# Hybrid mixer layer on eight cores: the head norm centred and gated on DVE, scaled by the root on Pool

### What does this kernel compute?

```python
def _normalize(xf):
    mu = jnp.mean(xf, -1, keepdims=True)
    var = jnp.mean(jnp.square(xf - mu), -1, keepdims=True)
    return (xf - mu) * lax.rsqrt(var + EPS)

def head_norm(y, g):
    B, L, W = y.shape
    yf = _normalize(y.astype(jnp.float32).reshape(B, L, W // NORM_HEAD, NORM_HEAD))   # 128 per head
    return (yf.reshape(B, L, W) * g).astype(y.dtype)

def mixer_out(y_a, h_b, o_pre, norm_g, w_out):
    y = head_norm(jnp.concatenate([y_a, h_b], -1), norm_g)
    y = jnp.concatenate([y[..., :GMLP_W], y[..., GMLP_W:] * jax.nn.sigmoid(o_pre)], -1)
    return jnp.einsum('blw,wd->bld', y, w_out)
...
        hb, o_pre, _ = mlstm_branch(px[..., 2 * GMLP_W:], *mparams, ctx_state)
        x = layer_norm(ALPHA * x + g1 * mixer_out(ya, hb, o_pre, mix_norm_g[l], w_out[l]), ln1_g[l], ln1_b[l])
        f_x = conv_ffn(x * (1 + sc2) + sh2, w_up[l], ffn_conv_w[l], ffn_conv_b[l], w_down[l], rows)
```

### What does the change do?

On ACT the four operations that normalized h (one a head) are gone, and on DVE the shift that fed them. DVE instead does four operations a tile of the form (h - mean) * o, in place, once the moments are there and o has landed; it does not wait for the root. Pool's operation reads the result and multiplies by the reciprocal root, broadcast over each head's columns, in place of multiplying by o; it waits for DVE's operation and for the root.

```diff
-    nmh = sb("nmh", [128, 8])
...
-    s_hsh = sem("h_shift")
-    s_hn = sem("h_normed")
+    s_hg = sem("h_centred_gated")
...
-        def h_norm(c):
-            act.wait_ge(s_hsh, c + 1)
-            for h in range(4):
-                n, t = 4 * (c % 2) + h, Hq[c % 2][:, h * 128:(h + 1) * 128]
-                ins = act.activation(out=t, in_=t, func=AF.Identity, bias=nmh[:, n:n + 1], scale=rstd[:, n:n + 1])
-            ins.then_inc(s_hn, 1)
-
...
         for p in range(NT + 4):
-            if 0 <= p - 1 < NT:
-                h_norm(p - 1)
             if 0 <= p - 2 < NT:
                 yT_ev(p - 2)
...
-        def h_shift(c):
-            dve.wait_ge(s_hrs, c + 1)
-            if c >= 2:
-                dve.wait_ge(s_hn, c - 1)
-            n = 4 * (c % 2)
-            dve.scalar_tensor_tensor(out=nmh[:, n:n + 4], in0=mv[:, n:n + 4, 0], scalar=-1.0, in1=rstd[:, n:n + 4], op0=ALU.mult, op1=ALU.mult).then_inc(s_hsh, 1)
+        def h_center(c):
+
+            dve.wait_ge(s_hmv, c + 1)
+            dve.wait_ge(s_ogin[c % 2], 16 * (c // 2 + 1))
+            for h in range(4):
+                t = Hq[c % 2][:, h * 128:(h + 1) * 128]
+                n = 4 * (c % 2) + h
+                ins = dve.scalar_tensor_tensor(out=t, in0=t, scalar=mv[:, n:n + 1, 0], in1=og_in[c % 2][:, h * 128:(h + 1) * 128], op0=ALU.subtract, op1=ALU.mult)
+            ins.then_inc(s_hg, 1)
...
             if p < NT:
-                h_shift(p)
+                h_center(p)
...
         def gate_h(c):
-            pool.wait_ge(s_hn, c + 1)
-            pool.wait_ge(s_ogin[c % 2], 16 * (c // 2 + 1))
+            pool.wait_ge(s_hg, c + 1)
+            pool.wait_ge(s_hrs, c + 1)
             if c >= 2:
                 pool.wait_ge(s_ytr, c - 1)
-            pool.tensor_tensor(out=yq[c % 2][:, 512:1024], in0=Hq[c % 2], in1=og_in[c % 2], op=ALU.mult).then_inc(s_y, 1)
+            r = rstd[:, 4 * (c % 2):4 * (c % 2) + 4]
+            pool.tensor_tensor(out=yq[c % 2][:, 512:1024].rearrange("p (a b) -> p a b", a=4), in0=Hq[c % 2].rearrange("p (a b) -> p a b", a=4),
+                               in1=r.unsqueeze(2).to_broadcast([128, 4, 128]), op=ALU.mult).then_inc(s_y, 1)
```

### What did one profiled run look like?

How to read it: one execution, slowest core, us unless ns; L and a number is a source line. 1 busy time by engine, 2 the same in 40 slices (tenths; PEclk the granted TensorE clock), 3 DMA queues, 4 the chain that set the end, 5 groups by cost and what they waited for, 6 DMA issues and landing times.

```text
span 1250.5 us, 21337 instructions; the slowest of 8 cores (1229.7 to 1250.5 us)
## 1 busy us (share of the span) xinstructions
PE 1062.8 (85%) x6497; PEld 538.8 (43%) x6497; DVE 851.1 (68%) x1992; ACT 626.7 (50%) x1188; POOL 636.3 (51%) x598
## 2 busy tenths in 40 slices
PE   4578978999899999983347777799999999999995
PEld 0144535445454444432234444344444444444442
DVE  0047765776848777767758886488888888856757
ACT  0057544443435565663658998655666666510000
POOL 1168247007003878774824775655555555435554
PEclk9879888898988999995558998899999999999998
DMA  8969975525100101013223774255664565233342
GB/s 231 219 195 240 219 266 194 194 68 179 59 1 10 43 35 39 30 47 123 68 63 114 173 212 149 94 75 68 79 81 61 68 84 61 48 111 113 101 135 84
DMA packets 105407, 138.63 MB, mean 111 GB/s; under 512 B 50128, under 2 KB 57680, under 8 KB 105296
## 3 DMA queue, kind: packets, MB, share of 16 engines
q1 hardware_dynamic: 52832, 113.56, 27.7%
q0 software_dynamic: 50448, 23.06, 15.4%
q10 hardware_dynamic: 2016, 0.67, 0.3%
HBM read 137.24 MB, written 23.07 MB: 128 GB/s over the span
## 4 chain that ended last, share of the span: by engine, by line
PE 60%; ACT 10%; DVE 10%; issue 8%; DMA 4%; POOL 3%; SPq 3%; DVEq 0%; ACTq 0%; POOLq 0%
PE pball L872 23%; PE pball L914 11%; PE pball L697 7%; PE pball L626 4%; PE pball L635 4%; PE pball L704 3%; ACT s_arena L1163 3%; DMA s_arena<-ctxrT 3%; ACT s_arena L1145 1%; SPq L402 1%; PE pball L839 1%; DVE s_arena L1373 1%; ACT s_arena L1125 1%; DVE s_arena L1371 1%; DVE s_arena L1387 1%
## 5 line engine op out<-in xcount | busy, mean ns | idle before, releaser
L872 PE MATMUL pball<-s_arena 128*128 128x512 bf16 x1344 | 293.5, 382 | 1.8 <-ACT s_arena L1163 1.8
L872 PEld LDWEIGHTS pball<-s_arena 128*128 128x128 bf16 x1344 | 132.1, 98 | 162.3 <-issue 5.9
L1776 POOL TENSOR_SCALAR s_arena<-s_arena,s_mod 128x512 bf16<-128x512 f32 (+1 forms) x144 | 111.7, 789 | 150.1 <-PE pball L635 73.0
L914 PE MATMUL pball<-s_arena 128*128 128x512 bf16 x672 | 145.4, 379 | 0.0
L1201 ACT ACTIVATE s_xt<-pball,s_fcb,s_fcw 128x512 f32<-128x512 f32 x112 | 87.1, 781 | 74.5 <-PE pball L872 74.5
L1885 POOL TENSOR_TENSOR s_arena<-s_xt 128x512 bf16<-128x512 f32 x56 | 71.3, 1273 | 92.6 <-ACT s_xt L1192 89.1
L697 PE MATMUL pball<-s_arena 128*128 128x512 bf16 x512 | 118.3, 383 | 0.0
L626 PE MATMUL pball<-s_arena 128*128 128x512 bf16 (+1 forms) x448 | 114.1, 404 | 0.0
L1688 DVE SCALAR_TENSOR_TENSOR s_xt<-pball,s_fcw,s_xt 128x504 f32<-128x504 f32 x112 | 82.6, 739 | 46.0 <-ACT s_xt L1201 45.1
L635 PE MATMUL pball<-s_arena 128*128 128x512 bf16 x416 | 104.7, 397 | 0.0
L914 PEld LDWEIGHTS pball<-s_arena 128*128 128x128 bf16 x672 | 65.7, 98 | 78.8
(11 more groups left out here) (259 smaller groups left out, 2141.0 us busy)
## 6 DMA issues: line engine op xcount, KB each, us to landing
s_arena<-xoT SPq DMA_DIRECT2D x12, 2048.0 KB, 10.9
s_arena<-w_up POOLq DMA_DIRECT2D x42, 256.0 KB, 5.3
s_arena<-w_ada SPq DMA_DIRECT2D x4, 2048.0 KB, 25.2
s_arena<-w_ada SPq DMA_DIRECT2D x32, 256.0 KB, 4.6
s_arena<-xT SPq DMA_DIRECT2D x4, 2048.0 KB, 10.2
s_xt<-x SPq DMA_DIRECT2D x16, 512.0 KB, 4.8
x1s<-s_arena SPq DMA_DIRECT2D x16, 512.0 KB, 2.9
s_arena<-x1s SPq DMA_DIRECT2D x16, 512.0 KB, 4.0
```

The lines of the kernel that those rows point to most:

```text
L872: mm = pe.matmul(PB[2 * ((u + 3) % 4) + w], lhsT=w_up[fc % NWU][:, w, k, :], rhs=h2T[:, k, g * 512:(g + 1) * 512], start=(k == 0), stop=(k ...
L914: mm = pe.matmul(PB[b + hlf], lhsT=gT[fc][:, i * 128:(i + 1) * 128], rhs=w_dn[fc][:, hlf * 512:(hlf + 1) * 512], start=(fc == 0), stop=(fc ...
L1776: ins = pool.tensor_scalar(out=hTs[sl % 2][:, k, g * W:(g + 1) * W], in0=xin[:, k, :], scalar1=mod[:, 8 + k, vec:vec + 1], scalar2=mod[:, ...
```

### How fast was the old version?

| what | us |
|---|---|
| time before, median of 3 (lowest, highest) | 1245.73 (1244.88, 1247.59) |
| the profiled execution's own time | 1252.12 |
| its span, slowest core | 1250.5 |
| spans of the 8 cores | 1229.7 to 1250.5 |
| busy in the span: PE, DVE, POOL, ACT | 1062.8, 851.1, 636.3, 626.7 |

### What did the forecast say?

DVE was to bound the loop once ACT is relieved: -0.28 us a pass, turned by waits of 0.5 to 1 us into about +0.4; 12 passes +5 us, less 1 us at the end, 1250 us, range 1241 to 1277.

### Did it help?

New time over old: 1.0228, so slower.

| | before | after |
|---|---|---|
| executions | 4 | 4 |
| median us (lowest, highest) | 1245.31 (1242.39, 1247.59) | 1275.68 (1268.78, 1363.23) |
| profiled execution, own time | 1252.12 | 1275.67 |
| its span, slowest core | 1250.5 | 1274.1 |

The kernel became slower: the ratio to the kernel before is 1.0228, with a 95% interval of 1.0198 to 1.0257, so slower beyond doubt, though whether by 2% or more is just open. Every ratio in this document leaves out the executions in which the cores of one die had a lower granted clock, such as the one of 1363.23 us, while the medians, lowest and highest times take in all. In the two profiled executions the difference of the spans is 23.6 us; the ratio stands for 28 us.

What follows compares the result with a forecast made beforehand.

Steps and rivals of the forecast that it cites:

- the likeliest case: Loop passes with Pool's affine: DVE waits 0.5 to 1 us, about +0.4 us a pass, predicted time 1250 us.
- ACT sets the pace before: Middle of the loop: ACT busy 38.36 of 40 us, against 33.22 for DVE and 33.93 for Pool.
- The pace passes to DVE: Loop: ACT loses 1.66 us a pass, DVE then sets the pace; left alone, a pass is some 0.28 us shorter.
- The sum, two waits and a shift out, four operations in: DVE's pass: loses waits of 0.67 and 0.30 us and the 0.53 us shift, together 1.50; gains four operations, 1.22 us.
- DVE's new operations wait out Pool's: Loop: DVE operations reading two SBUF tensors appear to wait out Pool's, 0.5 to 1 us a pass.
- Pool's second operation to get in between: Loop: Pool's second operation slips between DVE's four, about 2.4 us more a pass, some 28 us, near 1277 us; chance 0.3.
- The rival, the four meet no wait and the time is 1241 us: Loop: ACT's lead shifts Pool's operations, DVE alone paces the pass, 1241 us; no chance of its own, faster overall 0.24.
- The last tile saves 1 us more: Last tile, at the end of the loop: may save 1 us more.
- Pool's gating keeps its length and has slack: Pool's gating operation in the loop: should keep its length, and it has slack; no size given.

### Why was the prediction right about the direction and wrong about the likeliest case?

**What caused the 2.3%.** The changed kernel is slower because DVE's four new operations a tile and Pool's two affine operations of 1,024 columns (LayerNorm's gain and bias) hold each other up. Each of them reads two SBUF tensors, and the traces show that only one of the two engines executes such an operation at a time. Pool's second affine operation comes due while DVE's second is under way, gets its turn ahead of the third, and holds the third for 2.11 us; the first had already waited 0.32 us for Pool's first. That is 2.42 us a pass, less the 0.44 us that the pass gained, in the passes in which the affine operations run: a pass of the loop grew from 8.8 to 10.8 us, 22.9 us over 11 passes, of 23.6 us by which the profiled spans differ. The ratio of the times, 1.0228, stands for 28 us, of which about 5 stay unexplained. With the same four operations, at the same place, reading one of their tensors from PSUM, DVE's longest of them fell from 2,455 to 351 ns and the kernel was back at 0.996 of the time before. With one operation of 512 columns in place of four it was at 0.9925, with Pool's second affine operation left out at 0.9975. The rival, that DVE's added work makes the pass longer, falls with the run that read from PSUM, which has all of that work and a pass of 8.36 us.

**ACT sets the pace before: right.** It was busy 38.36 of 40 us, and in the profile's chain of work that ended last every instruction from 700 to 738 us was ACT's. Without its four operations, without the shift on DVE and without anything new there the kernel took 0.993 of its time.

**The pace passes to DVE, which alone would be 0.28 us a pass shorter: right, a little small.** In the changed kernel's chain of work every instruction from 688 to 712 us was DVE's. With one tensor read from PSUM, so that nothing collided, the pass was 8.36 us, 0.44 us shorter. The sum, two waits and a shift out, four operations in, used 1.22 us for the four, a mean from another place; they took 1.13.

**DVE's new operations wait out Pool's: right.** The prediction read this from a single number: a shift four columns wide that took 0.53 us and ended within 0.02 us of the end of Pool's operation. The first of the four did wait. The wait was taken as 0.5 to 1 us; it measured 0.32 us in the pass that begins at 699.79 us, between nothing and 1.08 us in the twelve passes, and 0.4 us on the mean. DVE was done with the operation in front of it 0.81 us ahead of the end of Pool's operation before (709.37 and 710.18), and 0.43 us ahead after (706.06 and 706.49). Against DVE, Pool's operation had moved forward by 0.38 us.

**The likeliest case, one wait for Pool's first operation, +0.4 us a pass and 1250 us: wrong.** The failed step is that DVE's four new operations were taken to run through once the first had its turn, and Pool's second operation to get in between only with a chance of 0.3. It got in in every one of the twelve passes, always ahead of the third: the four took 3.2 to 4.3 us each time. The extra cost of that case was given as 2.4 us a pass, some 28 us, near 1277 us; it measured 2.11 us for the held operation, and 1275.68 us came out. So the mechanism and its price were there, and its chance was far too low. The right direction is in part luck: of the chance of 0.58 given to slower only 0.3 was for this case, and the rest needed the first wait alone to be enough, which it is not. With Pool's second affine operation left out the first wait stayed, 0.31 us in most passes, against a gain of 0.44 us, the pass was 8.70 us, and the kernel took 0.9975 of the time before, no difference beyond the noise. The trace before held the two facts that make the meeting likely: Pool's second affine operation starts about 0.15 us after the first ends (707.83 + 2.35 = 710.18, next start 710.33), and DVE's four need 1.13 us. When DVE's first has waited for the end of Pool's first, its row of 1.13 us begins there, and 0.15 us later Pool's second is due, well before the row is over. Whether Pool gets its turn within such a row or behind it, the prediction's rows could not tell; that is what the chance of 0.3 had to cover.

**The rival, the four meet no wait and the time is 1241 us: it did not happen, its price was right.** In three of the twelve passes the first met no wait, but the third was held all the same. The run with one tensor from PSUM, which meets no wait at all, took 0.996 of the time before, 1240.3 us.

**The last tile saves 1 us more: wrong.** From its den to the first up-projection matmul it took 23.3 us before (765.45 to 788.7) and 23.7 us after (787.43 to 811.1). Its four operations took 4.30 us, the longest of all.

**Pool's gating keeps its length and has slack: the slack was right, the length wrong, without weight.** It fell from 1,271 to 1,043 ns, and only one instruction in the whole run, a matmul with w_out, waited for it, 0.6 us.

The Trainium skill says on the page "SBUF — State Buffer", in the section "SBUF: two separate sides", that DVE with two SBUF inputs and a GpSimd operation that reads SBUF take a shared pair of ports as "an **exclusive lock**, not a bandwidth split", held for the whole instruction. By that the held operation should end just behind Pool's, and the trace agrees: it ended 0.15 us after it, at 709.28 and 709.13 us. The same page, in "Who interferes with whom", says that a DVE instruction with at most one SBUF input, outside its two-port modes, does not contend; the run with a PSUM operand agrees, 340 to 351 ns in all 56 that read PSUM.

### What carries over to other kernels?

Before moving work to DVE, look at how many of its input tensors lie in SBUF and at what Pool does in that stretch. If both engines would read two SBUF tensors at once, cost it as exclusion by whole operations: one wait for the rest of Pool's operation, and one more whole operation of Pool for each that comes due while DVE's row of short ones runs. Two ways out were measured here: one operation in place of four turned 1.0228 into 0.9925, although its own wait stayed, and reading one tensor from PSUM gave 0.996. Both runs are tests that change what is computed: the one operation centred all four heads by the mean of the first, and the tensor in PSUM was not h. A kernel that centres each head by its own mean in one operation, or that keeps h in PSUM, was not tried, nor was placing the row where Pool is idle. And the prize is small: without any centring on DVE the kernel still took 0.993 of the time before.

### What did the runs show of the hardware that was not expected?

- Turns are given by the operation, not by the row, and always at the same place: in all twelve passes DVE's third operation was the one held, for 2.43 to 2.46 us, whether its first had waited (nine of those passes took 0.65 to 1.42 us for it) or not (0.34 us).
- The loss is uneven. In the pass that begins at 699.79 us Pool lost about 0.13 us (2.49 against 2.36 us for its second affine operation) and DVE 2.42 us, since DVE's operations are short and Pool's are long.
- Pool's product of 512 columns took 1,043 ns with a broadcast root as second tensor and 1,271 ns with a full one.
- Four operations of 128 columns took 1.13 us and one of 512 columns 0.74 us when Pool was quiet.
